# A hybrid attention block: sums of squares kept in a PSUM bank, per-row scales through DRAM, block transposes by DMA, and a new order of the first loads

## The diff under test

For tiles 2 to 7 VectorE adds the squares of all pieces in bank 7, and one fp32 matmul with ones sums them over partitions; tiles 0 and 1 stay. The scale rb(t) is written to DRAM as a row and read back with rows on partitions, for all tiles. Blocks of hn2 are turned by a transposing DMA on ScalarE's queue, straight into h2T; the gated network runs three instead of two units on the first half tile before it takes the second. The last two attention heads' transposes move a little later, and the wait for the last attention outputs moves to the banks that hold them. The loads of key weights, latent weights, value weights and positions wait for other pieces of x, the rotary tables are made and stored later, and x for tile 1 is asked for earlier.

The diff, without the new signals and their declarations:

```diff
@@ -145,7 +145,7 @@
     def natural(t):
-        put("nat", t=t, uses=take(1))
+        put("nat", t=t)
 
@@ -157,6 +157,7 @@
                 out.append(lambda c=c: put("psq", t=t, c=c - 1))
+        out.append(lambda: put("ssq", t=t))
         return out
@@ -210,19 +211,20 @@
         key(0, h)
-        if 1 <= h < 5:
-            put("rope", step=h - 1)
         if h == 1:
             natural(0)
-        if h == 5:
+        if h == 3:
             put("ask", t=1, after=uses[0] - 1)
+        if 3 < h < 8:
+            put("rope", step=h - 4)
     keys1 = spread_keys(1, range(5))
...
     ready(1, keys1)
+    put("ropest")
+    key(1, 5)
     lat("kl", 0)
-    key(1, 5)
     natural(1)
@@ -242,12 +244,12 @@
     natural(t)
+    key(t, 1)
     val(t, 0)
...
     put("seam")
-    key(t, 1)
     key(t, 2)
@@ -531,13 +533,10 @@
 
-    def transposes(j):
-        put("tr", j=j, uses=[one(), one()])
-
     for j in range(4):
...
             mix(j, ct, 1, False)
-            if j == 0 and ct == 3:
+            if j == 1 and ct == 1:
                 put("last")
@@ -545,18 +544,20 @@
             put("hn", j=0)
+            put("turn", j=0)
             put("hn", j=1)
+            put("turn", j=1)
     for j in (2, 3):
-        transposes(j - 2)
         put("hn", j=j)
+        put("turn", j=j)
     for j in range(4, 16):
...
         put("hn", j=j)
-        transposes(j - 2)
+        put("turn", j=j)
     for tg in range(2):
-        head = 2 if tg == 0 else 4
+        head = 3 if tg == 0 else 4
         units = [[(c, 0)] for c in range(head)] + [[(c, 1)] for c in range(head)]
@@ -566,9 +567,6 @@
                 put("up", tg=tg, c=c, tt=tt, n=n - len(unit) + k, use=one())
-            if tg == 0 and ui == 1:
-                transposes(14)
-                transposes(15)
             if tg == 1 and ui == 1:
@@ -894,7 +893,7 @@
                 kind, t = d["kind"], d.get("t")
-                if kind == "psq":
+                if kind == "psq" and t < 2:
                     c = d["c"]
@@ -902,14 +901,10 @@
                     m.then_inc(*pe_in.up(("psq", t, c)))
-                elif kind == "nat":
-                    n = d["uses"][0]
-                    pe.wait_ge(*l_id.at("id"))
-                    pe.wait_ge(*ac_in.at(("rbc", t)))
-                    b = bank_for(n)
-                    for blk in range(4):
-                        m = pe.matmul(b[:, blk:blk + 1], rb(t)[:, blk * 128:(blk + 1) * 128], identf[:, 0:1], True, True)
-                    m.then_inc(*pe_in.up(("acc", n), ("nat", t)))
+                elif kind == "psq" and d["c"] == 7:
+                    pe.wait_ge(*l_tri.at("tri"))
+                    pe.wait_ge(*dv_in.at(("ssq", t)))
+                    pe.matmul(banks[7], onesf, rb(t), True, True).then_inc(*pe_in.up(("psq", t, 7)))
                 elif kind in ("kl", "ql"):
@@ -1087,6 +1081,8 @@
                     b = mix_bank(d["use"])
+                    if d["use"][2] is None and d["use"][0] in (4, 5):
+                        pe.wait_ge(*dv_at.at(("out", 63)))
                     if d["use"][2] is None and d["use"][0] >= 6:
@@ -1098,21 +1094,13 @@
                         m.then_inc(*pe_ff.up(("mix", j, ct, half)))
-                elif kind == "tr":
-                    j = d["j"]
-                    pe.wait_ge(*dv_ff.at(("hn", j)))
-                    for half in range(2):
-                        mix_bank(d["uses"][half])
-                        for kq in range(8):
-                            k = half * 8 + kq
-                            m = pe.transpose(bf_bank(d["uses"][half][0])[:, kq, :], hn2[j % 2][:, k * 128:(k + 1) * 128], identb)
-                        m.then_inc(*pe_ff.up(("tr", j, half)))
                 elif kind in ("gate", "up"):
...
                     if tg == 0:
-                        pe.wait_ge(*ac_ff.at(("h2T", 8 + tt * 4 + 3)))
+                        for j in (8 + tt * 4 + 2, 8 + tt * 4 + 3):
+                            pe.wait_ge(*l_turn[j % 2].at(j))
                     else:
@@ -1166,7 +1154,7 @@
                     if n >= 2:
-                        ac.wait_ge(*pe_in.at(("psq", (n - 2) // 8, (n - 2) % 8)))
+                        ac.wait_ge(*(pe_in.at(("psq", (n - 2) // 8, (n - 2) % 8)) if n < 18 else dv_in.at(("sum", n - 2))))
                     ac.activation(out=sq[:, n % 2].rearrange("p a b -> p (a b)"), in_=xs[:, n % 3].rearrange("p a b -> p (a b)"), func=AF.Square).then_inc(*ac_in.up(("sq", t, c)))
@@ -1179,9 +1167,6 @@
                 elif kind == "psq" and d["c"] == 7:
-                    if t % 2 == 1 and t > 1:
-                        ac.wait_ge(*dv_in.at(("bank", LAST_USE[t - 2])))
-                        ac.wait_ge(*pe_in.at(("nat", t - 2)))
                     ac.wait_ge(*dv_in.at("epsb"))
@@ -1207,7 +1192,7 @@
                         ac.wait_ge(*s_v[v].at(d["v"] - 2))
-                    ac.wait_ge(*dv_in.at(("rnat", t)))
+                    ac.wait_ge(*l_rn.at(("rnat", t)))
                     ac.wait_ge(*pe_in.at(("acc", n[0])))
@@ -1253,9 +1238,19 @@
             ac.activation(out=rstd_att, in_=lnv_all[:, 0:32], func=AF.Exp, scale=-0.5).then_inc(*ac_ff.up("rstd_att"))
+
+            def turn(j):
+                i = j % 8
+                ac.wait_ge(*dv_ff.at(("hn", j)))
+                if j >= 8:
+                    ac.wait_ge(*s_h2[i // 4].at("h2"))
+                ac.dma_start(h2T[:, i // 4, :, i % 4 * 128:(i % 4 + 1) * 128], hn2[j % 2].rearrange("t (k d) -> t k d", k=16), transpose=True).then_inc(*l_turn[j % 2].landed(j))
+
             for d in MIX:
                 kind, tg = d["kind"], d.get("tg")
-                if kind == "hn":
+                if kind == "turn":
+                    turn(d["j"])
+                elif kind == "hn":
                     j = d["j"]
@@ -1264,14 +1259,6 @@
                     ac.activation(out=rs2[:, j:j + 1], in_=lnr2[:, j:j + 1], func=AF.Exp, scale=-0.5).then_inc(*ac_ff.up(("rs2", j)))
-                elif kind == "tr":
-                    j = d["j"]
-                    i = j % 8
-                    if j >= 8:
-                        ac.wait_ge(*s_h2[i // 4].at("h2"))
-                    for half in range(2):
-                        ac.wait_ge(*pe_ff.at(("tr", j, half)))
-                        ac.copy(h2T[:, i // 4, half * 8:(half + 1) * 8, i % 4 * 128:(i % 4 + 1) * 128], bf_bank(d["uses"][half][0])).then_inc(*ac_ff.up(("h2T", j), ("bank", d["uses"][half][1])))
                 elif kind == "gate":
@@ -1336,6 +1323,24 @@
 
+            def add_squares(n):
+                t, c = n // 8, n % 8
+                s = sq[:, n % 2]
+                dv.wait_ge(*ac_in.at(("sq", t, c)))
+                if c == 0:
+                    dv.wait_ge(*ac_in.at(("rbcln", t - 1)))
+                    dv.tensor_tensor(banks[7], s[:, 0], s[:, 1], ALU.add).then_inc(*dv_in.up(("sum", n)))
+                else:
+                    if c == 7 and t % 2 == 1 and t > 2:
+                        dv.wait_ge(*l_rn.at(("store", t - 2)))
+                    dv.wait_ge(*dv_in.now())
+                    dv.tensor_tensor(banks[7], banks[7], s[:, 0], ALU.add).then_inc(*dv_in.up())
+                    dv.wait_ge(*dv_in.now())
+                    if c < 7:
+                        dv.tensor_tensor(banks[7], banks[7], s[:, 1], ALU.add).then_inc(*dv_in.up(("sum", n)))
+                    else:
+                        dv.tensor_tensor(rb(t), banks[7], s[:, 1], ALU.add).then_inc(*dv_in.up(("sum", n), ("ssq", t)))
+
             for d in IN:
@@ -1351,10 +1356,10 @@
                         dv.tensor_scalar(hb(t)[:, k], xs[:, n % 3, kk], gat[:, k:k + 1]).then_inc(*dv_in.up(("h", t, k)))
-                elif kind == "nat":
-                    n = d["uses"][0]
-                    dv.wait_ge(*pe_in.at(("acc", n)))
-                    dv.tensor_copy(rnat[:, t], banks[n % 7][:, 0:4]).then_inc(*dv_in.up(("bank", n), ("rnat", t)))
+                    if t > 1 and c > 0:
+                        add_squares(n - 1)
+                elif kind == "ssq":
+                    add_squares(t * 8 + 7)
                 elif kind == "kl":
@@ -1580,7 +1585,7 @@
                     if j >= 2:
-                        dv.wait_ge(*pe_ff.at(("tr", j - 2, 1)))
+                        dv.wait_ge(*l_turn[j % 2].at(j - 2))
                     dv.scalar_tensor_tensor(hn2[j % 2], x1[j % 8], rs2[:, j:j + 1], gffn, ALU.mult, ALU.mult).then_inc(*dv_ff.up(("hn", j)))
@@ -1618,11 +1623,14 @@
             po.wait_ge(*l_x[4 % 3].at(4))
-            for h in range(1, 8):
+            po.dma_start(wfk[:, 1], w_fk[1]).then_inc(*l_wfk[1].landed("w"))
+            po.wait_ge(*l_x[6 % 3].at(6))
+            for h in range(2, 8):
                 po.dma_start(wfk[:, h], w_fk[h]).then_inc(*l_wfk[h].landed("w"))
+            po.wait_ge(*l_x[12 % 3].at(12))
             for i in range(4):
                 po.dma_start(wkl[:, i * 4:(i + 1) * 4], w_kl[:, i * 4:(i + 1) * 4]).then_inc(*l_wkl[i].landed("w"))
```

(39 more changed lines are left out.)

## What the kernel has to compute

```python
h = rms_norm(x, g_attn)                       # per row: x * rsqrt(mean(x*x) + eps) * g
q_lat, kv_lat, k_rope, fq, fk, fv, f_logit = split(h @ w_in)   # 512,256,64,1024,1024,1024,8
# MLA group, 8 heads: latents normalised, projected up; rotary key shared; chunk mask
# FoX group, 8 heads of 128: causal softmax with a cumulative log forget gate
mixed = concat(rms_norm(o_mla), rms_norm(o_fox))
x = x + mixed @ w_out                         # 2048 x 2048
h2 = rms_norm(x, g_ffn)
x = x + (silu(h2 @ w_gate) * (h2 @ w_up)) @ w_down             # hidden 5632
out = rms_norm(x, g_final)
```

## Where the time went without the edit

| what | value |
|---|---|
| median of 3 runs | 3669.95 us |
| the profiled execution | 3670.9 us, span 3669.4 us (slowest core) |
| TensorE busy | 3543.3 us, 97% |
| VectorE, ScalarE busy | 1066.5 us (29%), 1034.0 us (28%) |
| VectorE busy in 0-100, 100-200, 200-300 us | 33.31, 31.33, 35.97 us |
| TensorE busy in 0-100, 100-200, 200-300 us | 69.58, 93.66, 99.53 us |
| a VectorE addition, 128x512 float32 from a bank | 681 to 688 ns |
| DMA share, first three fortieths of the span | 8, 5, 3 tenths |
| one piece of x (512 KB) on ScalarE's queue | 4.2 us median from issue to landing |
| chain of work that ended last | TensorE 92%, VectorE 3%, DMA 2% |

### Its profile

One profiled execution on the slowest core, in us unless ns is written; L12 is line 12 of the kernel. 1 busy time (PEld: TensorE's weight loads), 2 busy tenths in 40 slices (PEclk: granted clock), 3 DMA queues, 4 the chain that ended last, 5 costly groups with the idle time before them and its releaser, 6 DMA issues.

```text
span 3669.4 us, 54193 instructions; the slowest of 8 cores (3661.9 to 3669.4 us)
## 1 busy us (share of the span) xinstructions
PE 3543.3 (97%) x20515; PEld 1831.8 (50%) x20901; DVE 1066.5 (29%) x2471; ACT 1034.0 (28%) x1633; POOL 189.1 (5%) x345
## 2 busy tenths in 40 slices
PE   6999999999988999999999999999999999999999
PEld 2555555565655666654444444444444444444444
DVE  3333223466656445345511010000012010110003
ACT  2222221577886666633310000000011000000001
POOL 0000001000010000000000000010010000001000
PEclk9999999999999999999999999999999999999999
DMA  8533325243361512366144444455188444436442
GB/s 202 129 97 111 105 88 120 78 106 88 82 148 44 111 42 49 57 186 227 60 79 75 77 79 75 75 98 86 29 159 240 89 75 78 77 69 114 87 75 104
DMA packets 182156, 364.18 MB, mean 99 GB/s; under 512 B 72400, under 2 KB 110160, under 8 KB 172080
## 3 DMA queue, kind: packets, MB, share of 16 engines
q0 software_dynamic: 46560, 177.53, 27.8%
q1 hardware_dynamic: 126128, 149.62, 13.4%
q10 hardware_dynamic: 9216, 33.56, 3.1%
HBM read 455.64 MB, written 73.47 MB: 144 GB/s over the span
## 4 chain that ended last, share of the span: by engine, by line
PE 92%; DVE 3%; DMA 2%; issue 2%; ACT 1%; DVEq 0%; SPq 0%; ACTq 0%; POOLq 0%
PE bank L88 92%; DVE arena L109 1%; PE bank L91 1%; DVE arena L103 1%; DMA arena<-xT 1%; ACT arena L94 1%; DMA arena<-s_ots 0%; DVE bank L103 0%; DMA arena<-s_rope 0%; DVE arena L100 0%; DMA arena<-w_fk 0%; DMA s_ktf<-arena 0%; ACT arena L97 0%; DVE arena L106 0%; SPq L121 0%
## 5 line engine op out<-in xcount | busy, mean ns | idle before, releaser
L88 PE MATMUL bank<-arena 128*128 128x512 bf16 (+4 forms) x20002 | 3522.4, 335 | 108.0 <-ACT arena L94 20.1
L88 PEld LDWEIGHTS bank<-arena 128*128 128x128 bf16 (+1 forms) x20388 | 1803.6, 98 | 1810.4 <-issue 144.8
L94 ACT ACTIVATE arena<-bank 128x1024 bf16<-128x1024 f32 (+1 forms) x496 | 390.6, 790 | 1238.7 <-PE bank L88 1233.1
L94 ACT ACTIVATE arena<-arena 128x512 bf16<-128x512 f32 (+6 forms) x266 | 196.7, 743 | 1052.2 <-DVE arena L103 627.0
L94 ACT ACTIVATE arena<-bank,arena 128x512 bf16<-128x512 f32 (+4 forms) x712 | 383.6, 634 | 292.5 <-PE bank L88 249.2
L103 DVE TENSOR_TENSOR arena<-arena,bank 128x512 bf16<-128x512 f32 x176 | 121.0, 688 | 1076.4 <-PE bank L88 1076.4
L103 DVE TENSOR_TENSOR arena<-bank,arena 128x258 f32<-128x258 f32 (+3 forms) x252 | 143.0, 586 | 696.0 <-PE bank L88 647.3
L109 DVE SCALAR_TENSOR_TENSOR arena<-arena 128x128 bf16<-128x128 f32 (+5 forms) x583 | 248.3, 483 | 62.6 <-ACT arena L94 53.5
L109 DVE SCALAR_TENSOR_TENSOR arena<-bank,arena 128x512 f32<-128x512 f32 (+2 forms) x208 | 148.7, 725 | 112.0 <-PE bank L88 93.9
L100 DVE COPY arena<-bank 128x258 f32<-128x258 f32 (+4 forms) x187 | 80.9, 454 | 199.2 <-PE bank L88 151.4
L103 DVE TENSOR_TENSOR bank<-bank,arena 128x512 f32<-128x512 f32 (+3 forms) x256 | 115.8, 493 | 64.0 <-PE bank L88 62.8
(11 more groups left out here) (33 smaller groups left out, 132.0 us busy)
## 6 DMA issues: line engine op xcount, KB each, us to landing
arena<-w_gate POOLq DMA_DIRECT2D x88, 512.0 KB, 5.0
arena<-w_up POOLq DMA_DIRECT2D x88, 512.0 KB, 5.0
arena<-w_down POOLq DMA_DIRECT2D x88, 512.0 KB, 5.5
arena<-xT ACTq DMA_DIRECT2D x64, 512.0 KB, 4.2
arena<-x_own SPq DMA_DIRECT2D x16, 1024.0 KB, 13.1
out<-arena SPq DMA_DIRECT2D x15, 1024.0 KB, 3.9
s_ktf<-arena SPq DMA_DIRECT2D x64, 128.0 KB, 2.6
s_vf<-arena SPq DMA_DIRECT2D x32, 256.0 KB, 2.0
```

Source lines behind the costliest of these rows:

```text
L88: return self if self.e is None else self.e.matmul(out, lhsT=lhsT, rhs=rhs, start=start, stop=stop)
L94: return self if self.e is None else self.e.activation(**kw)
```

## A guess before measuring

TensorE, busy for 97% of the span, was taken to bound the kernel; 22 (input) + 4 (start) + 17 (mixing) + 2 (end of attention) - 3 (collisions) = 42 us, from 3669.95 to 3628 us, range 3604 to 3654.

## Timing with the edit

Change in run time: +0.74%.

The kernel became slower. The ratio of the changed kernel to the kernel before is 1.0074, with a 95% interval of 1.0056 to 1.0093: some 27 us, from 3671.1 to about 3698 us. The forecast was 3628 us.

A forecast was written before the change was run, and what follows sets the result against it.

The forecast's parts named there:

- Squares summed in the bank and scales through DRAM: Input stage: 96 ones-matmuls give way to six fp32 matmuls and fp32 turns of the scales go, net 22 us gained.
- First loads: Start: holding back key weights and positions lets x in sooner against a 15.8 us TensorE hold, 4 us gained.
- TensorE's transposes: Mixing: sixteen transposes leave TensorE, 0.9 us for each of 14 blocks plus the last two and a wait, 17 us gained.
- The end of attention: End of attention: the reordering should win 2 us of a 2.14 us TensorE wait.
- A transpose in up to twice the 4.2 us of an x piece hides inside a period of 13.8 us: Mixing: a DMA transpose up to twice as slow as 512 KB of x stays hidden; a longer 20.7 us head covers the last.
- 3 us left for collisions with the loads of attention output: Mixing: 3 us taken off the gain for DMA transposes colliding with loads of attention output.
- the forecast's slower case: Mixing: 16 DMA transposes at 21 us each, awaited two blocks later, add 115 us, about 3760 us; chance of slower 0.14.

## Review

### Why the prediction was wrong

The forecast was 3628 us, faster by 42; the kernel came out slower by about 27 us (ratio 1.0074 to the kernel before, as all ratios here). The work that was to leave TensorE did leave it. The main cause of the measured outcome is new waits that outweigh it: one of 35.3 us in mixing, from DMA transposes that share the 16 DMA engines with the traffic of x, some 22 us at the start from the new order of loads and rotary steps, and one of 13.0 us at the last attention transposes. With the stores of the sums and the loads of x left out of mixing (and with them a part of the result), and every DMA transpose kept, the kernel took about 3667 us (ratio 0.9987, 0.9977 to 0.9997), and the wait of 35.3 us was gone: this alone turns the loss into a small gain.

- **Squares summed in the bank and scales through DRAM: net gain 22 us. Right.** The six fp32 matmuls took 6.1 us against 6 forecast, VectorE's additions 0.70 us each against 0.69, and TensorE had no wait between 159.9 and 560 us. The stretch from the start of the values to the end of attention was shorter by 20.9 us.
- **First loads: 4 us gained. Wrong in sign.** The step said that x comes in sooner when key weights and positions are held back, and looked at nothing else. x of the first tile did come sooner, but the key weights held back then met the first key store, which took 23.0 us to land, and the four key buffers were full: VectorE stood for 14.7 us, then had the rotary steps before it, and TensorE waited 17.3 us. With the old order of loads and rotary steps put back the time fell by 20 to 22 us (ratio 1.0015, 1.0002 to 1.0028).
- **TensorE's transposes: 17 us gained. The saving itself was about right.** 16.4 us of transposes and 2.7 us of wait for their copy went, and the longer head did cover the last block's transpose: there was no wait at the gates.
- **The end of attention: 2 us gained. Wrong.** The wait of 2.14 us went, but the last transposes' copies now stand on VectorE behind an addition that needs block 1 of x. That load landed at 1612.9 us, and TensorE waited 12.97 us. With these transposes put back where they were, that wait was gone and 3.3 us of it returned one block later; two runs of it took 3685.7 and 3691.3 us, too few for an interval. A term that stood in no step is the clock: when TensorE went on after this wait it was granted 0.50 of full speed (1.2 GHz) at first, from 1615.3 to 1621 us, and the stretch behind it took 47.9 us instead of 44.9.
- **"A transpose in up to twice the 4.2 us of an x piece hides inside a period of 13.8 us", with 3 us left for collisions with the loads of attention output. This step failed, and it carried the most.** The size is right for a transpose that runs alone: with the x traffic out of mixing it landed in 4.4 us in the median. But the estimate took the time of a transfer by its bytes, and a block turned by DMA is some 2,080 packets of 252 bytes (33,280 more packets and 8.39 MB more on that queue, for 16 blocks), while the traffic beside it, 37.10 MB in 6,576 packets between 1590 and 1860 us, runs in packets of 5.6 KB. My estimate from these counts, which takes one packet of each kind in turn: 2,080 / 16 = 130 packets on each engine, each waiting its turn behind one large packet of 0.28 us (42.1% of 16 engines over 270 us, by 6,576), make 36 us; blocks 0 and 1 landed after 26.9 and 46.6 us. The alternation itself was not seen packet by packet, and stays an explanation; that the traffic of x is the cause was shown by taking it away. By the Trainium skill, DMA: Bandwidth & Descriptors, section Queues, rings and completion order, an engine goes round its queues a whole packet at a time. The runs agree in that traffic of other queues stretches a transpose, from 4.4 us to 26.9 and 46.6; whether the packets counted here are the ones that take turns, no run shows. The same skill's Advanced Engine Details and Errata, section X-Bar Transpose (TRN2), holds transposing DMAs to be as fast as regular ones; in the kernel without the x traffic the 4.4 us here come close to the 4.3 us of a 512 KB piece of x, and beside 1 MB transfers 46.6 us do not.
- **How the slow transpose reached TensorE** was in the forecast's slower case only in part. It named the wait for the transpose two blocks back, at 21 us for every block, and 3760 us. In fact only the first two blocks were that slow, and the issue itself held ScalarE for 28.6 and 12.1 us, which put back the squares, the normalisations and, behind them in VectorE's order, the emptying of the banks. Later issues took 1.4 to 9.5 us and were hidden.
- **Was it one transpose behind another?** Not by itself: with the first two stores of x, and the load behind them, held back until both transposes had landed, the second issue took 3.0 us instead of 28.6, though the first was still in flight. But every issue of over 10 us, on the slowest core of that kernel and of the changed one, began behind a transpose that had not landed, and with none ahead the longest was 9.5 us; so the traffic starts the delay and the queue seems to add to it, in shares that no run separates. Holding the stores back did not help the time (ratio 1.0118, 1.0078 to 1.0157), because the same megabytes then fell on blocks 3 to 5, whose issues took 18.4, 10.7 and 22.3 us.
- **The parts add up, nearly.** The waits and savings sum to 26.9 us, the two traces differ by 29.2. The new input side with its order of loads, alone on the kernel before, gave 1.0005 (0.9989 to 1.0022), its gain and the loss of its start in balance. With TensorE's transposes put back in the changed kernel the ratio was 1.0042 (1.0024 to 1.0060): the DMA transposes, less what they saved, cost some 12 us, a rough figure.

### What to carry to other kernels

Cost a transposing DMA by its packets and by what else is in flight, not by its bytes: here 512 KB took 4.4 us alone and up to 46.6 us beside 1 MB transfers, and since blocks 0 to 8 bring both, delaying the one only moved the collision. An operation that leaves the busiest engine should not put a DMA of uncertain length into the queue of an engine whose next work others wait for. When the order of loads is changed in a stage whose queues are full, follow the stores as well as the loads: one late 128 KB store of a key kept the buffers full, and with the rotary steps behind it this cost more than the earlier x had won.

### What was not expected of the hardware

- The issue of a DMA transpose is not a constant: 1.4 to 2.5 us when little else moved, 28.6 us and, with the stores delayed, 22.3 us beside the x traffic, and the issuing engine does nothing in that time. The copies from SyncE's queue stretched far less: four 1 MB loads of x took 5.43 us to issue.
- A transposed block of 512 KB went as about 2,080 packets of 252 bytes.
- A 128 KB store took 23.0 us to land at the start, behind loads on the other queues, and about 2 us at the quickest later.
- When TensorE went on after the 12.97 us wait its granted clock was 0.50 of full speed (1.2 GHz) from 1615.3 to 1621 us, so the wait cost about 3 us more than its row says.
